# Differential attention: values with tokens on partitions, roots as columns on a diagonal

## The edit

The product with the values is taken for each half head, with the turned weights as the stationary operand and the values as the moving one, so that tokens lie on partitions. The sum of squares is then a sum along a row, which ScalarE gives with the square; the mean, reciprocal and root work on one column for each half head. The roots of half heads 0 to 9 are taken in the last two steps of the loop, those of 10 to 15 behind it. VectorE multiplies the identity by a half head's roots, and one product with this diagonal both scales a half head and turns it back to channels on partitions. The high and low parts are taken from that product in PSUM, with the gain as a scale. From half head 3 on, VectorE copies an older product ahead of the weights of the current half head, and behind them in the last two. Two weight splits of the output projection move behind heads of the norm. The order of the output projection's products changes: all eight chunks of the first pair of slabs, then the second pair. The list of semaphores is left out below.

```diff
--- before.py
+++ after.py
@@ -82,7 +82,9 @@
 TILE = P // TILES
 K_BATCHES = HEADS // TILES
 K_SPREAD_BANK = ((5, 2, 3, 6), (5, 2, 3, 7))
-EARLY_HEADS = 6
+EARLY_UNITS = 10
+UNITS = 2 * HEADS
+TURN_BANK = (6, 7, 4, 5)
 Z_AT = (1, 9, 17, 26)
 SOFT_AT = (2, 10, 19, 27)
 SUM_AT = (5, 13, 22, 30)
@@ -648,9 +650,22 @@
             return 4 + 2 * (n % 2)
-        def value_bank(h):
-            return 2 if h < EARLY_HEADS else 4 + h - EARLY_HEADS
+        def value_bank(n):
+            return {UNITS - 3: 4, UNITS - 2: 5}.get(n, 2)
+        def unit_tokens(n):
+            return oT[:, n * P:(n + 1) * P]
+        def root_rows(h):
+            return qk[:, h * QKW + SEQ:h * QKW + 2 * SEQ]
+        def unit_sums(part, i):
+            first, last = ((0, EARLY_UNITS), (EARLY_UNITS, UNITS))[i]
+            return tr[:, part * UNITS + first:part * UNITS + last]
         def q_scale(n):
@@ -668,9 +683,6 @@
         def pair_decay(p):
             return decay[:, 2 * (p % 2) * DEC_W:2 * (p % 2 + 1) * DEC_W]
-        def late_tiles(i):
-            return slice(TILE * (EARLY_HEADS % TILES) if i else 0, P)
         def unit_cols(x, n):
@@ -1321,47 +1333,59 @@
                 h, q = n // 2, n % 2
                 act.wait_ge(S["at_done"], n + 1)
                 if h >= 2:
-                    act.wait_ge(S["o_done"], h - 1)
+                    act.wait_ge(S["o_done"], n - 3)
                 dst = aTs[h % 2][:, :].rearrange("p (k n) -> p k n", k=4)[:, :, q * P:(q + 1) * P]
                 nc.scalar.activation(dst, bank(3).rearrange("p (k n) -> p k n", k=4), ACT.Copy).then_inc(S["at_copied"], 1)
-            def o_square(h):
-                act.wait_ge(S["o_copied"], h + 1)
-                nc.scalar.activation(qk[:, h * QKW:h * QKW + SEQ], oT[:, h * SEQ:(h + 1) * SEQ], ACT.Square).then_inc(S["on_sq"], 1)
+            def o_square(n):
+                act.wait_ge(S["o_copied"], n + 1)
+                h, q = n // 2, n % 2
+                nc.scalar.activation(qk[:, h * QKW + q * P:h * QKW + (q + 1) * P], unit_tokens(n), ACT.Square, accum_out=tr[:, n:n + 1]).then_inc(S["on_sq"], 1)
             def o_root(i):
                 act.wait_ge(S["on_var"], 2 * i + 2)
-                x = slice(i * SEQ, (i + 1) * SEQ)
-                nc.scalar.activation(tq[late_tiles(i), x], tr[late_tiles(i), x], ACT.Sqrt).then_inc(S["on_rstd"], 1)
+                nc.scalar.activation(unit_sums(3, i), unit_sums(2, i), ACT.Sqrt).then_inc(S["on_rstd"], 1)
             def o_hi(h):
-                act.wait_ge(S["on_full"], h + 1)
-                nc.scalar.activation(chunk(nhi, h, part=slice(0, SEQ)), oT[:, h * SEQ:(h + 1) * SEQ], ACT.Copy).then_inc(S["on_hi"], 1)
-            last = 2 * HEADS - 1
+                act.wait_ge(S["on_turned"], h + 1)
+                nc.scalar.activation(chunk(nhi, h, part=slice(0, SEQ)), bank(TURN_BANK[h % TILES], SEQ), ACT.Copy, scale=gqk[:, 0:1]).then_inc(S["on_hi"], 1)
+            last = UNITS - 1
             exps(0)
-            for n in range(2 * HEADS):
-                if n in KEEP_AT:
+            for n in range(last):
+                if n in KEEP_AT and n < last - 1:
                     keep_v(*KEEP_AT[n])
-                if n < last:
-                    exps(n + 1)
-                if n == last:
-                    o_root(0)
+                exps(n + 1)
+                if n == last - 1:
+                    break
                 turned_copy(n)
                 if n in V_SPLIT_AT:
                     split_after(*V_SPLIT_AT[n])
-                if n % 2 and 3 <= n < last:
-                    o_square((n - 3) // 2)
-            o_square(EARLY_HEADS)
+                if 3 <= n < last - 2:
+                    o_square(n - 3)
+            keep_v(*KEEP_AT[last - 1])
+            o_root(0)
+            turned_copy(last - 1)
+            turned_copy(last)
             o_hi(0)
-            o_square(EARLY_HEADS + 1)
-            for h in range(1, 4):
-                o_hi(h)
+            o_square(UNITS - 6)
+            o_square(UNITS - 5)
+            o_hi(1)
+            o_square(UNITS - 4)
+            o_square(UNITS - 3)
+            o_hi(2)
+            o_square(UNITS - 2)
+            o_square(UNITS - 1)
             o_root(1)
-            for h in range(4, HEADS):
-                o_hi(h)
+            o_hi(3)
+            split_after(3, 0)
+            o_hi(4)
+            o_hi(5)
+            split_after(3, 1)
+            o_hi(6)
+            o_hi(7)
             plain("wo", squares=(2, SEQ), late=mod_late(2, 0, 2))
             norm_root(2, SEQ)
             ffn("l0f2", SEQ, squares=(3, SEQ), late=mod_late(3, 2, 0))
@@ -2070,60 +2094,64 @@
                 link(v.tensor_scalar(e0, e0, rinv[:, 2 * q:2 * q + 1], None, ALU.mult))
                 v.scalar_tensor_tensor(out=e0, in0=e1, scalar=rsum2[:, 2 * q + 1:2 * q + 2], in1=e0, op0=ALU.mult, op1=ALU.add).then_inc(S["a_done"], 1)
-            def o_copy(h):
-                dve.wait_ge(S["o_done"], h + 1)
-                v.tensor_copy(oT[:, h * SEQ:(h + 1) * SEQ], bank(value_bank(h), SEQ)).then_inc(S["o_copied"], 1)
+            def o_copy(n):
+                dve.wait_ge(S["o_done"], n + 1)
+                v.tensor_copy(unit_tokens(n), bank(value_bank(n), P)).then_inc(S["o_copied"], 1)
             def o_inverse(i):
-                x = slice(i * SEQ, (i + 1) * SEQ)
-                part = late_tiles(i)
-                dve.wait_ge(S["on_ss"], i + 1)
-                v.tensor_scalar(tq[part, x], bank(4 if i else 2, SEQ, SEQ, parts=part), 1.0 / P, EPS, ALU.mult, ALU.add).then_inc(S["on_var"], 1)
+                dve.wait_ge(S["on_sq"], (EARLY_UNITS, UNITS)[i])
+                v.tensor_scalar(unit_sums(1, i), unit_sums(0, i), 1.0 / P, EPS, ALU.mult, ALU.add).then_inc(S["on_var"], 1)
                 dve.wait_ge(S["on_var"], 2 * i + 1)
-                v.reciprocal(tr[part, x], tq[part, x]).then_inc(S["on_var"], 1)
-            def o_full(h):
-                o = oT[:, h * SEQ:(h + 1) * SEQ]
-                dve.wait_ge(S["on_spread"], h + 1)
-                v.scalar_tensor_tensor(out=o, in0=o, scalar=gqk[:, 0:1], in1=bank(6 + h % 2, SEQ), op0=ALU.mult, op1=ALU.mult).then_inc(S["on_full"], 1)
+                v.reciprocal(unit_sums(2, i), unit_sums(1, i)).then_inc(S["on_var"], 1)
+            def o_diag(h):
+                dve.wait_ge(S["on_rstd"], 1 if 2 * h < EARLY_UNITS else 2)
+                v.tensor_tensor(root_rows(h).rearrange("p (q n) -> p q n", q=2), const("ident").unsqueeze(1).to_broadcast([P, 2, P]),
+                                tr[:, 3 * UNITS + 2 * h:3 * UNITS + 2 * h + 2].unsqueeze(2).to_broadcast([P, 2, P]), ALU.mult).then_inc(S["on_diag"], 1)
             def o_lo(h):
                 dve.wait_ge(S["on_hi"], h + 1)
-                v.tensor_tensor(chunk(nlo, h, part=slice(0, SEQ)), oT[:, h * SEQ:(h + 1) * SEQ], chunk(nhi, h, part=slice(0, SEQ)).bitcast(F32), ALU.subtract).then_inc(S["on_lo"], 1)
-            last = 2 * HEADS - 1
+                v.scalar_tensor_tensor(out=chunk(nlo, h, part=slice(0, SEQ)), in0=bank(TURN_BANK[h % TILES], SEQ), scalar=gqk[:, 0:1],
+                                       in1=chunk(nhi, h, part=slice(0, SEQ)).bitcast(F32), op0=ALU.mult, op1=ALU.subtract).then_inc(S["on_lo"], 1)
+            last = UNITS - 1
             dve.wait_ge(S["qk_rstd"], 2)
             rows_max(0)
             rows_max(1)
-            for n in range(2 * HEADS):
+            for n in range(UNITS):
+                if 3 <= n < last - 1:
+                    o_copy(n - 3)
                 weights(n)
                 if n + 2 <= last:
                     rows_max(n + 2)
-                if n % 2 and 3 <= n < last:
-                    o_copy((n - 3) // 2)
                 if n in V_SPLIT_AT and n < last - 1:
                     split_after(*V_SPLIT_AT[n])
-            o_inverse(0)
-            o_copy(HEADS - 2)
-            o_full(0)
-            split_after(3, 0)
-            o_full(1)
+                if n >= last - 1:
+                    o_copy(n - 3)
+                if n == last - 1:
+                    o_inverse(0)
+            o_diag(0)
+            o_diag(1)
+            o_copy(UNITS - 3)
+            o_copy(UNITS - 2)
+            o_diag(2)
             o_lo(0)
-            o_copy(HEADS - 1)
-            o_full(2)
+            o_copy(UNITS - 1)
+            o_diag(3)
             o_lo(1)
-            split_after(3, 1)
-            o_full(3)
+            o_diag(4)
             o_lo(2)
             o_inverse(1)
-            o_full(4)
             o_lo(3)
-            o_full(5)
+            o_diag(5)
+            split_after(3, 0)
             o_lo(4)
+            o_diag(6)
             o_lo(5)
-            o_full(6)
-            o_full(7)
+            o_diag(7)
+            split_after(3, 1)
             o_lo(6)
             o_lo(7)
@@ -2946,33 +2974,28 @@
                     ins = pe.transpose(bank(3, P, kc * P), ee[:, 2 * q * BOTH + kc * P:2 * q * BOTH + (kc + 1) * P], const("ident"))
```

(70 more changed lines are left out.)

## The computation

```python
# N_HEADS = 8, HEAD_DIM = 64, V_DIM = 128, n = 256 tokens, 512 keys, lambda_init = 0.2
def diff_attn_core(q, k, v, lam):
    s = jnp.einsum('bqhcd,bkhcd->bhcqk', q.astype(jnp.float32), k.astype(jnp.float32))
    p = jax.nn.softmax(s * (1.0 / math.sqrt(HEAD_DIM)), axis=-1)
    a = p[:, :, 0] - lam * p[:, :, 1]
    return jnp.einsum('bhqk,bkhe->bqhe', a.astype(v.dtype), v)

def diff_head_out(o, sub_g, w_o, lambda_init):
    b, n = o.shape[:2]
    o = rms_norm(o, sub_g) * (1.0 - lambda_init)   # over the 128 values of a head, for each token
    return o.reshape(b, n, V_WIDTH) @ w_o
```

## The kernel as it stood

| what | value |
|---|---|
| time, median of 3 runs (lowest, highest) | 1885.44 us (1884.31, 1885.93) |
| the profiled execution: time | 1884.43 us |
| the profiled execution: span | 1882.7 us |
| mean granted TensorE clock | 0.989 |
| busy: PE, weight load, VectorE, ScalarE | 97%, 85%, 72%, 50% |
| chain of waits, by engine | PE 87%, DVE 6%, ACT 3%, DMA 2%, issue 2% |
| DMA queue with the weights | 65.5% of 16 engines' span |

### One profiled run, no edit

How to read it: one execution, slowest core, us unless ns; L and a number is a source line. 1 busy time by engine, 2 the same in 40 slices (tenths; PEclk the granted TensorE clock), 3 DMA queues, 4 the chain that set the end, 5 groups by cost and what they waited for, 6 DMA issues and landing times.

```text
span 1882.7 us, 31598 instructions
## 1 busy us (share of the span) xinstructions
PE 1830.6 (97%) x12135; PEld 1601.7 (85%) x12135; DVE 1347.2 (72%) x1976; ACT 949.5 (50%) x1477; POOL 0.2 (0%) x4
## 2 busy tenths in 40 slices
PE   6999999999999899999999999999999989999997
PEld 4777777776877799999999999999998977777786
DVE  5888999986776766677667666677776753337797
ACT  4324765753345454455445454455555443336675
POOL 0000000000000000000000000000000000000000
PEclk8999999999999999999999999999999989999999
DMA  9967997986411356666666456666645437779894
GB/s 321 271 180 229 303 285 217 301 249 201 118 46 46 100 170 184 196 185 179 188 194 174 123 167 185 189 180 178 170 131 174 142 135 269 277 277 359 299 359 193
DMA packets 516044, 383.21 MB, mean 204 GB/s; under 512 B 13769, under 2 KB 473170, under 8 KB 515794
## 3 DMA queue, kind: packets, MB, share of 16 engines
q1 hardware_dynamic: 515408, 381.25, 65.5%
q10 hardware_dynamic: 514, 0.30, 0.1%
HBM read 380.45 MB, written 1.05 MB: 203 GB/s over the span
## 4 chain that ended last, share of the span: by engine, by line
PE 87%; DVE 6%; ACT 3%; DMA 2%; issue 2%; ACTq 0%; DVEq 0%; SPq 0%
PE ps L2556 18%; PE ps L2558 17%; PE ps L2557 17%; PE ps L3292 3%; PE ps L3294 3%; PE ps L3293 3%; PE ps L2569 2%; PE ps L2570 2%; PE ps L2571 2%; PE ps L3322 2%; PE ps L3320 2%; PE ps L3321 2%; PE ps L3308 1%; DVE lo L1587 1%; DMA modw<-in_w_mod 1%
## 5 line engine op out<-in xcount | busy, mean ns | idle before, releaser
L2556 PE MATMUL ps<-nhi,hi 128*128 128x258 f32 (+2 forms) x1904 | 581.8, 306 | 0.8 <-DVE lo L1587 0.8
L2558 PE MATMUL ps<-nhi,lo 128*128 128x258 f32 (+2 forms) x1904 | 580.0, 305 | 0.0
L2557 PE MATMUL ps<-nlo,hi 128*128 128x258 f32 (+2 forms) x1904 | 578.3, 304 | 0.0
L1587 DVE TENSOR_TENSOR lo<-raw,hi 128x1024 fp32r<-128x1024 f32 (+2 forms) x388 | 460.7, 1189 | 111.5 <-ACT hi L1057 110.8
L1057 ACT ACTIVATE hi<-raw 128x1024 fp32r<-128x1024 f32 (+2 forms) x388 | 396.1, 1025 | 228.4 <-PE ps L2558 172.9
L2556 PEld LDWEIGHTS ps<-nhi,hi 128*128 128x128 f32 x1904 | 360.4, 189 | 26.6 <-issue 7.6
L2558 PEld LDWEIGHTS ps<-nhi,lo 128*128 128x128 f32 x1904 | 359.3, 189 | 16.1
L2557 PEld LDWEIGHTS ps<-nlo,hi 128*128 128x128 f32 x1904 | 359.7, 189 | 15.6
L2556 PE MATMUL ps<-hhi,hi 128*128 128x256 f32 (+1 forms) x576 | 177.2, 308 | 0.0
L2557 PE MATMUL ps<-hlo,hi 128*128 128x256 f32 (+1 forms) x576 | 176.6, 307 | 0.0
L2558 PE MATMUL ps<-hhi,lo 128*128 128x256 f32 (+1 forms) x576 | 176.6, 307 | 0.0
(11 more groups left out here) (446 smaller groups left out, 2986.5 us busy)
## 6 DMA issues: line engine op xcount, KB each, us to landing
raw<-in_ffn_w_gu SPq DMA_DIRECT2D x176, 512.0 KB, 4.7
modw<-in_w_mod SPq DMA_DIRECT2D x56, 1024.0 KB, 7.6
raw<-in_ffn_w_d SPq DMA_DIRECT2D x64, 512.0 KB, 4.2
raw<-in_w_in SPq DMA_DIRECT2D x36, 512.0 KB, 4.5
raw<-in_w_exp_gate SPq DMA_DIRECT2D x32, 512.0 KB, 6.5
raw_more<-in_w_exp_gate SPq DMA_DIRECT2D x32, 512.0 KB, 7.9
raw<-in_w_exp_up SPq DMA_DIRECT2D x32, 512.0 KB, 7.8
raw_more<-in_w_exp_up SPq DMA_DIRECT2D x32, 512.0 KB, 5.6
```

Source lines behind the costliest of these rows:

```text
L1587: v.tensor_tensor(lo[:, s], raw[:, s], hi[:, s].bitcast(F32), ALU.subtract).then_inc(lo_ready, 1)
L2556: pe.matmul(bank(u, T), w_hi(u, k), h_, start=(k == 0), stop=False)
L2557: pe.matmul(bank(u, T), w_hi(u, k), l_, start=False, stop=False)
L2558: ins = pe.matmul(bank(u, T), w_lo(u, k), h_, start=False, stop=(k == nk - 1))
```

## Timing with the edit

The kernel needs nearly the same time, 0.45% less.

| | before | after |
|---|---|---|
| time, median of 6 runs | 1884.95 us | 1876.64 us |
| lowest, highest | 1883.92, 1885.93 | 1873.22, 1879.43 |
| profiled execution: time, span | 1884.43, 1882.7 | 1873.48, 1871.7 |
| mean granted clock in it | 0.989 | 0.991 |

The ratio is 0.9955, with a 95% interval of 0.9943 to 0.9968. The medians are 8.3 us apart. The profiled execution after is one of its fastest, so its trace shows more, 11.0 us. The kernel before was run again beside the experiments and took 1884.32 and 1885.15 us there, so medians of different sets compare to about 1 us.

The account below looks back on a forecast made before the run. TensorE was to bound the loop, dependencies and then VectorE the end. Some 6 to 7 us there, with the loop 7.5 to 8, less perhaps 0.5 for the clock, gave 1877.5 us, range 1873 to 1882.

Parts of the forecast that it names:

- The loop: Loop over half heads: TensorE sets the pace, a head's values stay 1.7 to 1.8 us, some 1 us of waits hidden.
- The feared stall of VectorE: Loop: copy ahead of weights waits for values, 1 us in 13 half heads, 13 us; chance of slower 0.05.
- The two reciprocals in the path: Before the projection: reciprocals of 1.76 and 1.75 us shrink to some 0.2 each; projection products start 4.5 us earlier.
- Sums and spreads go, a diagonal and a turn come: Attention's end: sum and spread products go; a diagonal (about 0.4 us) and turn (about 0.45 us) per head come.
- VectorE sets the pace at the end: After projection products start: VectorE paces with diagonal, lo split (about 0.48 us), late copies and two weight splits.
- The round's end: First projection round: hole before the last two heads goes; end near 635.5, some 6 to 7 us earlier.

## Looking back

### Why the prediction held, and which of its steps did not

**The measured outcome and its cause.** The kernel became 8.3 us faster (1884.95 to 1876.64, ratio 0.9955, 0.9943 to 0.9968); 1877.5 was forecast, within 1873 to 1882. The main cause is the end of the attention, from the turn of the weights of half head 13 to the last product of the first projection round. At full clock it took 30.8 us before (measured with extra products in TensorE's idle holes, which kept the clock up) and 25.4 us after: 5.4 us. As it then also holds one half head of values that the loop held before, 0.9 us, the gain on the same work is 6.3 us. It has two parts. TensorE's waits there fell from 7.2 to 3.1 us, as it no longer waits for two roots over 256 columns, and weight splits no longer stand ahead of the normed heads. And the eight sum and eight spread products of the norm, 5.8 us of TensorE's time, gave way to eight turns of 0.45 us, 3.6 us. The loop gave 0.6 us, and the clock, which the filled holes won back for the kernel before, about 1.6 us in the medians (1884.32 to 1882.77, with an interval of 0.8 to 4.3 us). The three make 8.5, against 8.3 measured.

**The loop.** It was said that values by half heads cost TensorE what they cost by heads and that some 1 us of small waits would vanish. The first held: eight passes take 0.89 us for a half head and took 1.73 for a head. Of the waits 0.6 us vanished (0.9 to 0.3). The loop is 1.5 us shorter (68.04 to 66.51), but the other 0.9 us are the half head of values that moved behind it. The feared stall of VectorE in the copy ahead of the weights, priced at 13 us, did not come: TensorE is busy 66.21 of the loop's 66.51 us.

**The two reciprocals in the path.** The forecast put them first, with 4.5 us ahead of the first projection product. That stretch became 4.6 us shorter in the traces (13.01 to 8.40), but 1.6 of these were the clock: at full clock it took 11.38 before. The width does lie in the path: with mean, reciprocal and root over 256 columns put back as extra work, the kernel took 1879.24 us, 2.6 us more, and TensorE waited 2.41 us for the second step instead of 0.30. But the first step added only 0.76 us, since VectorE had room there. Without the fall of the clock behind the longer hole, the two cost some 2.2 us. Their place was worth nothing: with the first step back behind the weights of the last half head the kernel took 1875.59 us.

**Sums and spreads go, a diagonal and a turn come.** This step failed in its size. The forecast priced what comes, at 0.4 and 0.45 us a head, and gave what goes no time. Eight sums and eight lone spreads put back as extra work, narrow roots kept, made it 1882.91 us, 6.3 us more, and the two stretches at the end 5.65 us longer. A lone spread of two passes holds TensorE for 0.62 us, not for the 0.43 us that two passes of 256 columns take in the values (1.73 / 4), and in the kernel before one stands ahead of most heads' chains. The old norm's products took 5.8 us, as some of its spreads ran in pairs, and the turns take 3.6, so the exchange is worth about 2.2 us by this estimate.

**VectorE sets the pace at the end.** This held for a part of the round only. From 618.0 to 623.7 us the chain of waits runs over VectorE and ScalarE, and TensorE waits 1.7 us for diagonals there; the rest of the round, to 633.2 us, is TensorE's own work. Over the whole round TensorE was busy 15.33 of 17.01 us, and the extra products lengthened the two stretches by 5.65 us of the 7.1 us that they take themselves (2.1 for the sums, 8 x 0.62 for the spreads), so it had little room. Two weight splits (a slab of the output projection's weights cut into its high and low part) ahead of the normed heads instead of behind cost 1.3 us of the two stretches and nothing that the medians show (1876.91).

**The round's end.** Projection products were placed at 617 us and the end of the round at 635.5; they came at 616.2 and 633.2. The forecast had measured its gain of 6 to 7 us from a round with the clock down in it, and took off 0.5 us in case it fell again. It did not in the profiled execution: 1.00 in all three stretches, where it had been 0.87 and 0.92 in the last two. At full clock the change is worth 6.9 us (6.3 and 0.6), less than the 7.5 to 8 of the forecast, and the clock made up for it. So it is in part luck that the time came within 1 us of the forecast. These rows of the chain before show both levels (start us, us, what), with eight passes of the values at 1.73 and 3.40 us and a projection pass at 0.12 and 0.21:

```profile
594.70 1.73 PE ps L2956 x8
...
616.82 3.40 PE ps L2956 x8
...
629.95 0.12 PE ps L3009
...
630.95 0.21 PE ps L3008
```

The slow rows run at 1.2 GHz and the fast ones at 2.4, and TensorE had stood idle for 1.9 and 2.5 us shortly ahead of the two slow stretches; behind a third hole, of 1.48 us, the clock did not fall. The Trainium skill, page "TensorE: Matmul & The Clock Gate", section "Part 1: The HAM clock gate", says that the engine's default is the throttled state and that activity releases it, with these two levels; the trace agrees, in passes that take 1.8 to 2 times as long. The profiled execution with wide roots shows the same behind its new hole of 2.4 us: a clock of 0.91 in the round.

**What stays open.** The exchange of products (about 2.2 us), the width of the roots (some 2.2 us of waits, 3.4 us with the fall of the clock) and the place of the splits (1.3 us) were each tried on the new kernel, not on the old one, and may overlap. The last two make 3.5 of the 4.1 us by which the waits fell. That the small waits of the loop went because the values are spread over all half heads was not tried by itself. The hole of 1.48 us in front of the last two heads is gone; the order of the projection products did not remove it, since with the old order the kernel took 1876.81 us and the same stretches. That turns are issued three heads ahead would explain it, and was not tried alone.

### What to carry to other kernels

Put a reduction on the axis along which an engine already streams: a sum that comes with the square took the sums and the spreads off TensorE, and roots of one column shortened the steps of VectorE and ScalarE between them. Price small products on a busy TensorE by their time from start to the next start, as the exchange of 16 small ones for 8 turns (about 2.2 us) was as much a gain as the reciprocals that stood out in the chain (some 2.2 us of waits). Compare stretches only with the same work in them: of the 1.5 us by which the loop became shorter 0.9 had only moved. An idle hole on TensorE can cost twice, once as a wait and once at the lower clock behind it, as the holes of 1.9 and 2.5 us did here; filling the holes with idle products tells the two apart.

### What was not expected of the hardware

A product on a quarter of TensorE's array (32 rows or 32 columns of 128) costs more alone than in company. Two spreads on different row groups take 0.63 us together, one alone 0.62; six sums on different column groups take 0.99 us, one alone 0.54. The Trainium skill, page "TensorEngine Tiling (Array Packing)", section "Key Properties", says that tiles work independently but that a change of the tiling mode drains the engine; the rows agree with the first, and the 0.19 us by which a lone spread exceeds its two passes (0.43) fit the second, though no run here separates them from other causes. The reciprocal's time goes by columns almost alone: 217 ns for 10 and 191 ns for 6, against 1.75 us for 256, on 64 partitions as on 128.
